# A decoder trunk on eight cores: a reordered seam, and DMA transposes for some of TensorE's

## The edit

It does four things. In groups 1 to 3, the transposes into `xT` of tiles 0 to 3 (ahead of the up-projection) and of tiles 0 to 5 (ahead of layer 1), and all attention output transposes, are issued as DMA transposes by SyncE; the attention outputs of these groups lie in free rows of `ar` instead of two halves of `tb`. ScalarE's copy of a tile transposed by TensorE becomes a step of its own (`xc`), so that it can stand elsewhere than the transpose. At the seams the order of steps changes: the transposes stand ahead of the next tile's LayerNorm statistics, and the third column of the up-projection is begun before the last tile is transposed (groups 1 to 3). The order of the mixer in groups 1 to 3 (`PLAN_P`) is a new one.

```diff
@@ PLAN_P: another order of the same steps
+    def at(self, g, t):
+        return self.tb[:, 8 + t % 2, :] if g == 0 else self.ar[:, 20 + t // 2, (t % 2) * 512:(t % 2) * 512 + 512]
+    def by_dma(self, g, which, t):
+        return g > 0 and t < (4 if which == 1 else 6)
+    def xT_here(self, g, l, which, t0, n):
+        out = []
+        for t in range(t0 // 128, (t0 + n) // 128):
+            s = ("tr", g, l, which, t)
+            out.append(self.dm("xd%d" % t).at(s) if self.by_dma(g, which, t) else self.sg("act_xT").at(s))
+        return out
+    def turn(self, g, l, which, t):
+        return [("tr", g, l, which, t), ("xc", g, l, which, t)]
@@ steps_out
-            o += [("wo", g, l, t), ("lst", g, l, 0, t)]
+            o += [("wo", g, l, t)]
+            if n >= 3:
+                o += self.turn(g, l, 1, T[n - 3])
+            o += [("lst", g, l, 0, t)]
             if n > 0:
                 o += [("lnm", g, l, 0, T[n - 1])]
-            if n >= 3:
-                o += [("tr", g, l, 1, T[n - 3])]
@@ steps_up
-            o += [("tr", g, l, 1, t) for t in T[:4]]
-            o += [("tr", g, l, 1, t) for t in T2[:-3]]
-            o += col(J[0], "a", "A") + col(J[0], "g", "A") + [("tr", g, l, 1, T2[-3])]
-            o += col(J[1], "a", "A") + [("tr", g, l, 1, T2[-2])]
-            o += col(J[1], "g", "A") + [("tr", g, l, 1, T2[-1])]
+            o += sum([self.turn(g, l, 1, t) for t in T[:4] + T2[:-3]], [])
+            o += col(J[0], "a", "A") + [("xc", g, l, 1, T2[-3])] + col(J[0], "g", "A") + [("tr", g, l, 1, T2[-3])]
+            o += [("xc", g, l, 1, T2[-2])] + col(J[1], "a", "A") + [("tr", g, l, 1, T2[-2])]
+            o += [("xc", g, l, 1, T2[-1])] + col(J[1], "g", "A")
+            if g == 0:
+                o += [("tr", g, l, 1, T2[-1])]
+            else:
+                o += col(J[2], "a", "A") + [("tr", g, l, 1, T2[-1])]
             o += self.glu(g, l, J[0], "A")
...
@@ steps_down
             if hf == 1:
+                if l < L - 1:
+                    o += self.turn(g, l + 1, 0, t - 3) if t >= 3 else []
                 o += [("lst", g, l, 1, t)]
...
@@ pe, and likewise act
-            elif k == "tr":
+            elif k == "tr" and not self.by_dma(s[1], s[3], s[4]):
...
-            elif k == "atr":
+            elif k == "atr" and s[1] == 0:
@@ sp
+            elif k == "tr" and self.by_dma(s[1], s[3], s[4]):
+                _, g, l, which, t = s
+                e.wait_ge(*sg("dve_ln").at(("lnm", g, l, 0, t) if which else ("lnm", g, l - 1, 1, t)))
+                e.dma_start_transpose(out=self.xT[:, :, t * 128:(t + 1) * 128], in_=self.y16(which, t)).then_inc(*dm("xd%d" % t).up(s))
+            elif k == "atr" and s[1] > 0:
+                _, g, l, t = s
+                e.wait_ge(*sg("dve_at").at(("pv", g, l, t)))
+                e.dma_start_transpose(out=self.ar[:, 0:4, t * 128:(t + 1) * 128], in_=self.at(g, t)).then_inc(*dm("atd%d" % t).up(s))
```

More of the change, by code:

```diff
@@ L226, in y16, with at_here @@
         return self.wide(4 if t == 8 else t % 4)
+    def at(self, g, t):
+        return self.tb[:, 8 + t % 2, :] if g == 0 else self.ar[:, 20 + t // 2, (t % 2) * 512:(t % 2) * 512 + 512]
+    def at_here(self, g, l, t):
+        s = ("atr", g, l, t)
+        return self.sg("act_at").at(s) if g == 0 else self.dm("atd%d" % t).at(s)
     def new(self, e, waits):
@@ L332, in steps_mixer @@
         if l > 0:
[L333 to L337, removed]
+            o += sum([self.turn(g, l, 0, t) for t in T[:4] + T2[:-3]], [])
+            o += [("fm", g, l, "q", 0, "A"), ("fm", g, l, "q", 1, "A")] + self.turn(g, l, 0, T2[-3])
+            o += [("fm", g, l, "q", 2, "A"), ("fm", g, l, "q", 3, "A")] + self.turn(g, l, 0, T2[-2])
+            o += [("fm", g, l, "k", 0, "A")] + self.turn(g, l, 0, T2[-1])
         else:
@@ L434, in steps_up @@
         if hf == 0:
-            o += [("tr", g, l, 1, t) for t in T[:4]]
-            o += [("tr", g, l, 1, t) for t in T2[:-3]]
-            o += col(J[0], "a", "A") + col(J[0], "g", "A") + [("tr", g, l, 1, T2[-3])]
-            o += col(J[1], "a", "A") + [("tr", g, l, 1, T2[-2])]
-            o += col(J[1], "g", "A") + [("tr", g, l, 1, T2[-1])]
-            o += self.glu(g, l, J[0], "A")
[L441 to L445, removed]
+            o += sum([self.turn(g, l, 1, t) for t in T[:4] + T2[:-3]], [])
[6 more added lines that the diff above has]
+                o += col(J[2], "a", "A") + [("tr", g, l, 1, T2[-1])]
+            o += self.glu(g, l, J[0], "A")
+            if g > 0:
+                o += col(J[2], "g", "A") + self.glu(g, l, J[1], "A")
+            first = J[:2] if g == 0 else J[:3]
+            late = [(J[1], "A")] if g == 0 else [(J[2], "A")]
+            for j in first:
+                o += col(j, "a", "B") + sum([self.glu(g, l, jj, pp) for jj, pp in late], []) + col(j, "g", "B")
+                late = [(j, "B")]
         else:
@@ L457, in steps_up @@
                 o += [("sffl", g, l, 6 * hf + n // 2 + 2)] if 6 * hf + n // 2 + 2 < 12 else []
+            if hf == 0:
+                o += [("xadd", g, l, 0, t) for t in ([n - 2] if n < 8 else T[6:])]
+                if J[n] in first:
+                    continue
             o += col(j, "a", "AB") + sample(j - 1, 2)
@@ L462, in steps_up @@
             late = [(j, "AB")]
-            if hf == 0:
-                o += [("xadd", g, l, 0, t) for t in ([n - 2] if n < 8 else T[6:])]
         if g == 0:
@@ L492, in steps_down @@
                 prev = t
-                if l < L - 1:
-                    o += [("tr", g, l + 1, 0, t - 3)] if t >= 3 else []
         if hf == 1:
@@ L523, in steps_layer @@
             o += [("gprep",) + nxt]
-        o += self.steps_down(g, l, 1, late)
         if self.last_p(g):
             o += [("fst", g, l)]
-        return o
+        return o + self.steps_down(g, l, 1, late)
     def piece_of(self, s):
@@ L555, in make_order @@
         for s in o:
-            if s[0] == "tr":
+            if s[0] in ("tr", "xc"):
                 if s in seen:
@@ L657, in pe @@
                 if k == "up" or l > 0:
-                    for w in self.new("pe", [sg("act_xT").at(("tr", g, l, 1 if k == "up" else 0, (t0 + n) // 128 - 1))]):
+                    for w in self.new("pe", self.xT_here(g, l, 1 if k == "up" else 0, t0, n)):
                         e.wait_ge(*w)
@@ L682, in pe @@
                         for t in range(t0 // 128, (t0 + n) // 128):
-                            for w in self.new("pe", [sg("act_at").at(("atr", g, l, t))]):
+                            for w in self.new("pe", [self.at_here(g, l, t)]):
                                 e.wait_ge(*w)
@@ L843, in pe @@
                 pb = ps[:, b, :].bitcast(BF16)
-                at = self.tb[:, 8 + t % 2, :]
+                at = self.at(g, t)
                 for c in range(4):
@@ L917, in act @@
                 e.activation(self.esinkT[:], self.esinkT[:], AF.Exp).then_inc(*sg("act_E").up("sink"))
-            elif k == "tr":
+            elif k == "xc" and not self.by_dma(s[1], s[3], s[4]):
+                s = ("tr",) + s[1:]
                 t = s[4]
@@ L1192, in dve @@
                 e.wait_ge(*sg("pe_pv").at(s))
-                if t >= 2:
+                if t >= 2 and g == 0:
                     e.wait_ge(*sg("pe_atr").at(("atr", g, l, t - 2)))
@@ L1200, in dve @@
                 e.wait_ge(*sg("dve_rec").at(s))
-                e.tensor_tensor(self.tb[:, 8 + t % 2, :].rearrange("p (h g d) -> p g h d", g=2, h=4), pv[:, :, :, 0:64],
+                e.tensor_tensor(self.at(g, t).rearrange("p (h g d) -> p g h d", g=2, h=4), pv[:, :, :, 0:64],
                                 sc[:, 8:16].rearrange("p (g h) -> p g h", g=2).unsqueeze(3).to_broadcast([128, 2, 4, 64]),
@@ L1386, in dve @@
                     if which == 1 and 4 <= t < 8:
-                        e.wait_ge(*sg("pe_tr").at(("tr", g, l + 1, 0, t - 4)))
+                        v = ("tr", g, l + 1, 0, t - 4)
+                        e.wait_ge(*(dm("xd%d" % (t - 4)).at(v) if self.by_dma(g, 0, t - 4) else sg("pe_tr").at(v)))
                 e.scalar_tensor_tensor(dst, xr, rs, self.lnbc[:, 1, :], ALU.mult, ALU.add).then_inc(*sg("dve_ln").up(s))
```

## What the kernel has to compute

```python
h = x @ w_in[l]      # q, k, v, gu, gv, sb, sc, sh
attn = sliding_window_attention(q, k, v)                     # window 128
gm   = gu * (tril(W_s) @ LN(gv) + b_s)                       # chunks of 128
scv  = sb * causal_dwconv(sc * sh)
gates = sigmoid(x @ w_gate + b_gate)
merged = gates[0] * (attn @ p_attn) + gates[1] * (gm @ p_gmlp) + gates[2] * (scv @ p_conv)
x = LayerNorm(ALPHA * x + merged @ w_o)
up = causal_dwconv(x @ w_up) + conv_b;  a, g = split(up)
x = LayerNorm(ALPHA * x + (silu(g) * a) @ w_down)
```

## Where the time went without the edit

| | |
|---|---|
| time of three runs | 4182.19, 4588.8, 4730.04 us (median 4588.8) |
| profiled execution's own time | 4199.47 us |
| its span, slowest core (core 2) | 4197.5 us (cores 4166.1 to 4197.5) |
| mean granted TensorE clock of the cores | 0.987 to 0.994 of full speed |
| TensorE busy | 4086.9 us, 97% of the span |
| VectorE, ScalarE, GpSimd busy | 63%, 43%, 24% |
| DMA moved | 440.83 MB, mean 105 GB/s |

### One profiled run, no edit

How to read it: one execution, slowest core, us unless ns; L and a number is a source line. 1 busy time by engine, 2 the same in 40 slices (tenths; PEclk the granted TensorE clock), 3 DMA queues, 4 the chain that set the end, 5 groups by cost and what they waited for, 6 DMA issues and landing times.

```text
span 4197.5 us, 66814 instructions; the slowest of 8 cores (4166.1 to 4197.5 us)
## 1 busy us (share of the span) xinstructions
PE 4086.9 (97%) x22256; PEld 1950.3 (46%) x22256; DVE 2630.1 (63%) x3255; ACT 1786.7 (43%) x3166; POOL 1004.7 (24%) x1381
## 2 busy tenths in 40 slices
PE   7999999999999999999999999999999999999998
PEld 3454455454444444444444444444444444444443
DVE  2647576657566566656576475674756656665657
ACT  2226464237443354524443254542734234452444
POOL 0003432006310053101530033220421005320153
PEclk8899999999999999999999999999999999999999
DMA  8567555575663222132233222112225222212221
GB/s 171 137 137 157 130 140 123 118 153 132 150 198 96 96 93 79 47 96 108 91 102 120 79 96 96 51 69 101 85 82 147 81 108 73 79 50 85 97 91 58
DMA packets 108384, 440.83 MB, mean 105 GB/s; under 512 B 12880, under 2 KB 28496, under 8 KB 84944
## 3 DMA queue, kind: packets, MB, share of 16 engines
q0 software_dynamic: 63136, 296.01, 27.0%
q1 hardware_dynamic: 29648, 69.25, 5.6%
q10 hardware_dynamic: 15264, 71.31, 4.4%
HBM read 426.93 MB, written 95.62 MB: 124 GB/s over the span
## 4 chain that ended last, share of the span: by engine, by line
PE 86%; DVE 5%; issue 4%; DMA 3%; ACT 2%; DVEq 0%; POOL 0%; ACTq 0%; POOLq 0%
PE ps L667 57%; PE ps L878 15%; PE ps L697 8%; PE ps L719 2%; DVE x_tok L1127 2%; DVE x_tok L1379 1%; PE ps L859 1%; DMA xT<-xpT 1%; DMA wr<-wpk 1%; PE ps L801 1%; DMA wr<-wscr 1%; PE ps L709 1%; PE ps L634 0%; PE ps L754 0%; DMA wscr<-wr 0%
## 5 line engine op out<-in xcount | busy, mean ns | idle before, releaser
L667 PE MATMUL ps<-xT,wr 128*128 128x512 bf16 (+1 forms) x12816 | 2639.9, 364 | 70.7 <-ACT xT L921 28.3
L667 PEld LDWEIGHTS ps<-xT,wr 128*128 128x128 bf16 x12816 | 1196.6, 98 | 1426.9 <-issue 163.9
L1023 ACT ACTIVATE tw<-ps,prm 128x1024 f32<-128x1024 f32 (+1 forms) x448 | 458.0, 1023 | 609.4 <-PE ps L667 604.9
L1399 DVE SCALAR_TENSOR_TENSOR tw<-ps,prm,tw 128x1023 f32<-128x1023 f32 (+1 forms) x448 | 471.5, 1053 | 316.1 <-ACT fcl L1039 137.0
L878 PE MATMUL ps<-ar 128*128 128x512 bf16 x2904 | 636.4, 381 | 6.8 <-DVE cs L1407 6.8
L993 ACT ACTIVATE tb<-ps,prm 128x1024 bf16<-128x1024 f32 (+1 forms) x200 | 215.8, 1079 | 707.2 <-PE ps L667 707.1
L1401 DVE SCALAR_TENSOR_TENSOR tw<-ps,prm,tw 128x1022 f32<-128x1022 f32 (+1 forms) x448 | 471.9, 1053 | 47.9 <-DVE tw L1399 1.4
L1463 POOL DMA_DIRECT2D wr<-wscr x198 | 111.6, 564 | 1505.2 <-PE ps L697 710.5
L1516 POOL TENSOR_TENSOR ar<-tw 128x1024 bf16<-128x1024 f32 (+1 forms) x224 | 423.8, 1894 | 178.6 <-ACT tw L1054 175.0
L878 PEld LDWEIGHTS ps<-ar 128*128 128x128 bf16 x2904 | 284.4, 98 | 349.0 <-issue 13.4
L1340 DVE TENSOR_TENSOR tw<-ps,tb 128x1024 f32<-128x1024 f32 (+1 forms) x136 | 158.0, 1162 | 377.5 <-PE ps L697 377.1
(11 more groups left out here) (135 smaller groups left out, 3007.0 us busy)
## 6 DMA issues: line engine op xcount, KB each, us to landing
wr<-wscr POOLq DMA_DIRECT2D x108, 1024.0 KB, 5.2
wr<-wscr POOLq DMA_DIRECT2D x72, 768.0 KB, 4.5
wr<-wpk POOLq DMA_DIRECT2D x36, 1024.0 KB, 11.1
wscr<-wr ACTq DMA_DIRECT2D x36, 1024.0 KB, 5.7
wr<-wpk POOLq DMA_DIRECT2D x24, 768.0 KB, 9.5
wscr<-wr ACTq DMA_DIRECT2D x24, 768.0 KB, 8.8
ar<-wdscr POOLq DMA_DIRECT2D x12, 1536.0 KB, 8.8
x_tok<-xp SPq DMA_DIRECT2D x32, 512.0 KB, 5.5
```

The lines of the kernel that those rows point to most:

```text
L667: r = e.matmul(ps[:, b + h // 512, 0:m], lhsT=W[:, kc, c0:c0 + 128], rhs=self.xT[:, kc, t0 + h:t0 + h + m], start=(kc == 0), stop=(kc == 7))
L1023: e.activation(c, P, AF.Identity, bias=self.p_fcb(l, col), scale=self.p_fcw(l, 2, col)).then_inc(*sg("act_up").up(s))
L1399: e.scalar_tensor_tensor(c[:, 1:n], P[:, 0:n - 1], w1, c[:, 1:n], ALU.mult, ALU.add).then_inc(*sg("dve_tap1").up(s))
```

## Forecast, written ahead of the run

The prediction took TensorE, busy 97% of the span, as the bound. Savings of 19 + 11 + 20 = 50 us off the profiled 4199.5 us, less a part for late tiles, gave 4155 us, range 4115 to 4300 us.

## Measured

The edit saved 1.7% of the run time.

| | before | after |
|---|---|---|
| undisturbed runs | 4181.9 and 4182.2 us | 4111.3, 4113.0 and 4116.5 us |
| profiled execution's own time, and its span | 4199.5, 4197.5 us | 4113.0, 4111.4 us |
| spans of the cores in it | 4166.1 to 4197.5 us | 4100.7 to 4111.4 us |
| granted TensorE clock of the cores | 0.987 to 0.994 | 0.995 to 0.996 |
| ratio after / before | | 0.9833, 95% interval 0.981 to 0.9855 |

The change takes about 70 us off, 1.7%.

What follows compares the result with a forecast made beforehand.

Steps and rivals of the forecast that it cites:

- the sum: Total saving from moved row tiles, cheaper attention tiles and closed idle gaps: 19 + 11 + 20 = 50 us.
- The base: The time the saving was subtracted from: the profiled 4199.5 us.
- 19 us for 42 row tiles at 0.45 us each: Groups 1 to 3: 24 tiles ahead of the up-projection and 18 ahead of layer 1 leave TensorE, saving 19 us.
- 11 us for the attention transposes: 48 attention tiles of four matmuls each, at half a row tile's price, leave TensorE, saving 11 us.
- 20 us for the gaps ended by ScalarE's copies: TensorE idle gaps ended by ScalarE's copies of transposed tiles, 28.3 us in 14 waits: about three quarters gone, 20 us.
- The deduction for late landings, about 6 us: Part of the gain taken off for a seam that waits for its fourth tile's DMA transpose to land.
- The estimate of 3 to 5 us for a tile: Time of one 256 KB DMA transpose on SyncE's queue, estimated from a plain 512 KB store landing in 5.3 us.
- The way to the other side: DMA transposes at 10 us a tile land late: 195 us new waits, about 4340 us; slower by over 2%: 0.24.

## Review

### Why the prediction was wrong: the transposes' own time was priced, and the order of the steps was what paid

The forecast was 4155 us, a gain of 44 us, with a range from 4115 to 4300. Measured were 4111.3, 4113.0 and 4116.5 us, 70 us under the 4182 us of before, at and just under the lower end of the range. The direction was right; the sum was short, its base was too high, and its terms stood for the wrong causes.

**The main cause is the order of the steps at the seams.** With the reordered seams alone, every transpose still on TensorE, the kernel took 4141.0 and 4143.6 us, against 4182.5 to 4186.4 us of before timed beside it: 42 of the 70 us. The seam from the output projection to the up-projection lost 28.5 us over groups 1 to 3, and group 0, which has no DMA transpose at all, about 8 to 10 us. The mechanism is in ScalarE's timeline of before, at the last such seam:

```profile
3946.76 0.99 ACT L921 COPY xT<-ps 128x1024 bf16<-128x1024 bf16 x1
3948.99 1.15 ACT L1000 ACTIVATE tb<-x_tok,lnst 128x1024 bf16<-128x1024 f32 x1 [1.24 <-DVE lnst L1370]
3950.05 0.18 ACT L1000 ACTIVATION_READ_ACCUMULATOR tb<-x_tok,lnst 128x1 f32 x1
3950.32 0.20 ACT L1004 ACTIVATE lnst<-lnst 128x1 f32<-128x1 f32 x1
3950.68 0.20 ACT L1009 ACTIVATE rstd<-lnst 128x1 f32<-128x1 f32 x1
3950.78 0.99 ACT L921 COPY xT<-ps 128x1024 bf16<-128x1024 bf16 x1
```

TensorE had done the transposes of the fourth tile by 3946.0 us; ScalarE was free from 3947.75 us on, but its next step in the list was another tile's LayerNorm statistics, for which it waited 1.24 us on VectorE. The copy ended at 3951.77 us, and TensorE, idle for 2.02 us, went on at 3951.92. In the run with the seams' order alone TensorE goes through the same seam without a gap of this kind:

```profile
3896.93 0.61 PE L665 MATMUL ps<-identb,ar 128*128 128x128 bf16 x8
3897.38 3.62 PE L698 MATMUL ps<-xT,wr 128*128 128x512 bf16 x16
...
3907.61 67.50 PE L698 MATMUL ps<-xT,wr 128*128 128x512 bf16 x312
```

Before, these gaps were 25.0 us in 12 waits in groups 1 to 3; with the seams' order no wait for such a copy is left there. Short falls of the granted clock, one to five on each core behind group 0 before, are gone too; on core 4 it was two in the seams, by an estimate of 1.7 us each the rest of the 28.5 us. The seams' order has three parts, the copy ahead of the statistics, the copies ahead of the column reads, and the third column ahead of the last tile. No run separates them, nor what group 0's gain is made of.

**The base.** The prediction took 50 us off the 4199.5 us of the profiled execution. The undisturbed times of before are 4181 to 4187 us. The profiled execution had lost the difference on cores 2 and 3, before any step that the change touches. The stretches of core 2 (us, busy by engine, granted clock, DMA), before and after:

```profile
0.00:100.00 100.00, 68.59 (x417) 34.40 (x418) 25.52 (x52) 25.98 (x49) 8.21 (x16) 0.86 0.86 166
100.00:200.00 100.00, 97.42 (x638) 48.17 (x637) 69.91 (x117) 29.55 (x48) 2.64 (x5) 0.80 0.61 146
```

```profile
0.00:100.00 100.00, 68.34 (x503) 35.82 (x504) 31.07 (x64) 30.32 (x57) 8.22 (x16) 0.95 0.92 180
100.00:200.00 100.00, 94.41 (x669) 48.72 (x667) 73.44 (x119) 29.54 (x47) 3.70 (x7) 0.97 0.67 159
```

From 100 to 200 us, after a stretch in which TensorE was busy for 69 of 100 us in both, its mean granted clock was 0.80 of full speed before and 0.97 after, so in part of that stretch it ran at the lower of its two levels (1.2 and 2.4 GHz). What lowered it isn't known. The spans of the cores (4166.1 to 4197.5 us) and the fastest of the three runs, 4182.19 us, told that the base was high. From 4182 us the same sum would have given 4138 us and a range that holds the measured time; the gain itself would still have been 26 us short.

**19 us for 42 row tiles at 0.45 us each.** The price per tile is right: the output projections are 10.8 us shorter (24 tiles). That all of it shortens the kernel is what failed. But with only the row tiles put back on TensorE the kernel took 4118.8 to 4123.5 us, about 5 us over the change. The 24 tiles at the up-projection seam are worth nothing, because TensorE then waits 1.7 us in each seam for VectorE's normalising of a late tile, 10.1 us in six. Only the 18 ahead of layer 1 count, 8 us in the stretches.

**11 us for the attention transposes.** With these put back on TensorE alone the kernel lost 48 us (4159.4 to 4165.2 us), and with the old order of the mixer put back alone 41 us (4155.0 and 4156.3 us). Neither is a price by itself. Against the seams' order alone, the new plan (the mixer's new order) with TensorE's transposes makes the mixers 25 us longer (1406.1 against 1381.3 us), the DMA transposes in the old plan make them 12 us longer (1393.1), and both together 23 us shorter (1358.3), 3 of which go with the row tiles (1361.4 without them on the DMA). In the new plan TensorE's transposes come so close behind the attention output that it waits 18.5 us for VectorE to normalise it; in the old plan with the DMA's, projections get PSUM banks that VectorE has not yet read, 17.5 us of waits. The step that failed is to have counted a matmul's removal and to have left the new order of the mixer out of the sum.

**20 us for the gaps ended by ScalarE's copies.** Right as a mechanism and short in size: all 25.0 us of them went. The prediction gave them to the DMA's early landing and the order together; the seams' order does it alone, and the DMA without it does not: the waits for these copies were then 22.3 us. Group 0, where no transpose moves, was given nothing and got about 10 us.

**The deduction for late landings, about 6 us.** In the change TensorE waits for no DMA transpose. (With the old order of the mixer put back it did, up to 3.4 us at a time on core 1, ahead of the branch products.) The estimate of 3 to 5 us for a tile was right: 3.1 us. In the Trainium skill's "VectorE: DVE Perf Modes", section "The three transpose paths", a 128x128 bf16 transpose by DMA takes 1309 ns; eight of them one after another, the estimate by that page for one of these tiles, would be 10.5 us and would have made the seam late. The trace does not agree with such a sum: eight blocks in one instruction land in 3.1 us.

**The way to the other side** was a slow DMA transpose, 4340 us. The kernel can get slower with this idea, but by another road: with the DMA transposes alone, in the old orders, it took 4207.4 to 4213.1 us, 25 us more than before. TensorE then arrived earlier at the up-projection and waited 3.8 us in each seam for ScalarE's copy of the last tile, behind VectorE's LayerNorm and ScalarE's reads of four columns; and in the 5 us behind that gap its granted clock was 0.66, at the lower level in part, where it was 1.00 ahead of it and after. The order of the list is what VectorE and ScalarE follow, so time taken from TensorE alone comes back as a wait for them.

### What to carry to other kernels

At a seam, follow the last tile through all engines before pricing what leaves the busiest one: here 10.8 us of transposes left the output projections, and the up-projection behind them grew by 10.7 us, 10.1 of it waits for the normalisation. In a program where each engine walks one fixed list, a step's place in the list of the *helping* engines is a cost of its own; look for a copy that stands behind another tile's work that isn't ready. Ask several cores what ends a wait before naming its cause: with the DMA transposes in the old orders, six cores named ScalarE for the gap at this seam and two named VectorE. And where a change moves work and reorders it, the parts needn't add up: the mixers' two parts cost 25 and 12 us alone and gained 23 together, so a sum of separate prices can't give the result.

### What the runs showed of the hardware

A DMA transpose from SBUF to SBUF of 128x1024 bf16 landed in 3.1 us (median of 42), one of 128x512 in 3.2 us (of 48), so half the size saved nothing; the instruction for a row tile held SyncE's queue for 1.23 us. The 90 transposes added 70,464 packets under 512 bytes to the 12,880 of before and 17 MB, and the weight loads of 1024 KB from `wscr` beside them kept their 5.2 us. The Trainium skill's "Advanced Engine Details and Errata", section "X-Bar Transpose (TRN2)", says that such DMAs are as fast as regular ones; the trace agrees as far as it goes: 256 KB in 3.1 us beside 5.5 us for a plain store of 512 KB. Eight transposes of 128x128 on TensorE delayed the next matmul by 0.45 us, though each is shown as 219 ns long. With the DMA transposes in the old orders, TensorE stood idle for 3.75 us at the last up-projection seam on core 1, and its granted clock was 0.66 in the next 5 us; in the change, where its longest wait at these seams is 1.7 us, the cores' mean granted clock was 0.995 to 0.996.
